# Transformer layer with experts on one core: opening rearranged, softmax division on ScalarE, unread products in the routing

## The chip, the cores and the metric

The kernel runs on one core of one Trainium2 chip. The metric is the time of one execution on the device in microseconds (us); lower is better. The core's engines are TensorE (PE, matmuls and transposes), VectorE (DVE), ScalarE (ACT), GpSimd (POOL) and SyncE (SP, which here only issues DMAs). Each works through its own instructions in order; semaphores join them.

## The reference, cut to what matters

One layer on 256 tokens of width 1024, in float32, then a final norm:

```
x = x + (gate_a * gla(...) @ w_proj_a + gate_b * sgu(...) @ w_proj_b) @ w_mix_out    # from p = rmsnorm(x) @ w_in
x = x + cross_attn(rmsnorm(x), rmsnorm(mem), w_xq, w_xk, w_xv, w_xo)               # 4 heads of 256, 256 memory rows
x = x + moe(rmsnorm(x))                                                             # 32 experts, top 4, w_e1 1024x2048, w_e2 1024x1024
return rmsnorm(x)
```

Three places matter here. In `gla`, the decay is `log_sigmoid(a_low @ w_a2 + b_a) / 16`, where `a_low` is a product of the normed `x` with 16 columns of `w_in`, and it is summed along the tokens of each chunk of 64 (a cumulative sum). In `cross_attn`, `p = softmax(q k^T / 16)` for each head, and then `p @ v`. In `moe`, each token takes its top 4 of 32 logits, and every expert's two weight matrices (12.6 MB for each expert, 403 MB in all) are read from memory.

## The kernel before

**Stages.** The first part works through 21 weight pieces of 512 columns (`PIECES`, L62), each loaded in two halves of 1 MB into 4 raw slots (`load_half`, L346). The order of the pieces is that of the stages: qk, v, r, sv, u, the gates, the projections, the memory keys, the mixing product, the memory values, the queries (xq), the attention output (xo). Then come the routing and the loop over 32 experts, 4 of them unrolled ahead of a loop with a trip count computed on the chip.

**Split weights.** Each half of a piece is split into a high and a low part in float32r: ScalarE copies it to the high part (`high_part`, L545, its copy is L549), GpSimd subtracts (`low_part`, L462, L466). TensorE then makes three products for each block: high by high, high by low and low by high (`PART_PRODUCTS`, L1257). Three slots hold split halves; a slot is free when TensorE has used the half in it (`split_used`, L279). A raw slot is free when the low part has been made, and SyncE waits for that ahead of each further load (L349).

**Order.** Everything is written out by hand as one list for each engine. Groups of TensorE results are given the 8 PSUM banks in turn (`GROUPS`, L76); `filled` and `emptied` are the semaphores of a bank. ScalarE's list interleaves `high_parts(...)` with its own work, so a wait on ScalarE also delays the high parts that stand behind it.

**Opening.** SyncE loads `x`, then 16 columns for the decay (`wa`), `wa2`, the router's bias, four halves, `mem` and smaller tensors (L376 to L392). ScalarE and VectorE sum the squares of `x`. VectorE scales the rows (`scale_rows`, L803, L808) and TensorE transposes them (group `xT`, L1248). `scaled_T` (L825) applies the gain and splits into high and low: VectorE makes the high parts of `xT00` and `xT10` and all low parts, ScalarE the high parts of `xT01` and `xT11`. GpSimd splits `wa` (L490, L492) ahead of `low_part(0)`. TensorE then makes `aL` (L1339, the 16 columns), the q and k groups (L1314), `la` (L1348), and the products of v, r and sv (L1270). GpSimd masks `w_sgu` (L496) between `low_part(1)` and `low_part(2)`. From `la` a chain leads over VectorE (L859, L860), ScalarE (L589 to L593), VectorE (L866, the scans L871) back to ScalarE (`cum_made`, L595), which waits there ahead of `high_parts("sv", 1)`.

**Attention.** `scores(h)` (L1459) fills bank `sc{h}`; VectorE takes the row maximum (L1038) and multiplies it by -1/16 (L1041); ScalarE's `soft(h)` (L690) makes the exponentials and their sums; VectorE takes the reciprocal (L1046) and multiplies (L1048); TensorE transposes (`probs_T`), VectorE copies, and `attend(h)` (L1476) multiplies with the values. Heads 0 and 1 go first, then 2 and 3. After `ao3`, the last group of `attend`, SyncE issues the second expert chunk (L413, L414) and, in order, all others (L415 on).

**Routing and experts.** `route(t)` (L1091) makes the top 4 and the mask of 128 tokens, TensorE counts (L1532), `place(t)` (L1110) makes the places, and TensorE gathers the rows of expert 0 (L1546). Each expert then needs 6 chunks of 2 MB, 4 of `w_e1` (L1620) and 2 of `w_e2` (L1656). There are 8 chunk slots, and two more pieces of space are used once.

Of the kernel before, what the change touches and what calls it, by code (L numbers as in the profile page):

```python
# [18 lines left out]
P = 128  # L19
# [66 lines left out]
HIGH_BY_SCALAR = ["xT01", "xT11", "memT01", "memT11", "oT0", "oT1", "sboT0", "sboT1", "mT00", "mT01", "mT10", "mT11", "hT01", "hT11",  # L86
                  "ao0", "ao1", "ao2", "ao3"]
HIGH_BY_VECTOR = ["xT00", "xT10", "memT00", "memT10", "hT00", "hT10"]
# [21 lines left out]
def layer_program(nc, a, out):  # L110
    with ExitStack() as ctx:
# [20 lines left out]
        with ExitStack() as early:  # L132
# [3 lines left out]
            wa_parts = early_sb("wa_parts", [P, 2, DC, RANK], F32R)  # L136
            wa = early_sb("wa", [P, DC, RANK])
            wa2 = early_sb("wa2", [RANK, 2 * P])
            aT = early_sb("aT", [RANK, T])
# [39 lines left out]
        def cut(v, *dims):  # L179
# [75 lines left out]
            consts_made zeros_made eps_made x1_ss x2_ss f_ss wsgu_masked x_sq x_std x_rstd x_normed mem_sq  # L255
            mem_std mem_rstd mem_normed z_abs z_exp z_ln logs_made cum_made cum_exp cum_neg_exp cum_diff
            rest_exp keys_made r_sig r_gate sv_stat sv_mv sv_std sv_rstd sv_g sv_normed o_sq o_ss o_std
            o_rstd o_made mixed x1_sq x1_std x1_rstd x1_normed s_max s_neg s_exp s_rec x2_sq x2_std x2_rstd
# [86 lines left out]
        def _(sp):  # L345
# [36 lines left out]
            sp.dma_start(router_bias[:], a["b_router"][0:1, :].to_broadcast([P, N_EXP])).then_inc(s["wr_in"], 16)  # L382
            load_half(0)
            load_half(1)
            load_half(2)
            load_half(3)
            sp.dma_start(side[:], a["mem"][0].rearrange("(t p) d -> p t d", p=P)).then_inc(s["mem_in"], 16)
# [66 lines left out]
        def _(pool):  # L454
# [47 lines left out]
        def _(sc):  # L502
# [74 lines left out]
            emptied(sc, "vecs")  # L577
            high_scaled("xT", 0, 1, hT, G_MIX)
# [94 lines left out]

            high_scaled("hT", 0, 1, hT, G_X)
# [8 lines left out]
            copy_out("xq0", side_T[:, 0:2, :])  # L683
            copy_out("xq1", side_T[:, 2:4, :])
            high_parts("xo0", 0)

            def soft(h):
                sc.wait_ge(s["s_neg"], h + 1)
                for t in range(TT):
                    A.activation(probs[:, h, t, :], bank(f"sc{h}")[:, t * T:(t + 1) * T], ACT.Exp, scale=XDH ** -0.5,  # L690
                                 bias=stat[:, 40 + 2 * h + t:41 + 2 * h + t],
                                 accum_out=stat[:, 48 + 2 * h + t:49 + 2 * h + t]).then_inc(s["s_exp"], 1)

            soft(0)
            soft(1)
            high_parts("xo0", 1)
            copy_out("xq2", side_T[:, 4:6, :])
            copy_out("xq3", side_T[:, 6:8, :])
# [80 lines left out]
        def _(ve):  # L779
# [453 lines left out]
        def _(pe):  # L1233
# [100 lines left out]
            for half in range(2):  # L1334
                for t in range(TT):
                    emptied(pe, f"xT{t}{half}")
# [353 lines left out]
```

## Time and profile before

| | |
|---|---|
| median of 3 runs (lowest, highest) | 1239.55 us (1237.33, 1239.66) |
| the profiled execution's own time | 1240.13 us |
| its span in the profile | 1238.4 us |
| TensorE busy | 1163.7 us (94%) |
| VectorE, ScalarE, GpSimd busy | 345.8, 277.7 and 206.6 us |
| main DMA queue | 452.84 MB, 89.0% of the span of 16 engines |
| TensorE's granted clock over the execution | 0.993 |

The span runs from the first to the last recorded instruction; the execution's own time is 1.73 us longer. A busy share is an average over stages with different limits, so the busy 94% of TensorE does not say that TensorE sets the end.

### The profile page before, as it was taken

The page shows a single profiled execution, that of the slowest core. Times are in us where ns is not written, and L with a number is a line of the kernel's source. Part 1 is how long each engine was busy: PE and PEld are TensorE (multiplying, and loading weights), DVE is VectorE, ACT ScalarE, POOL GpSimd, SP SyncE. Part 2 cuts the span into 40 slices and gives each one's busy share as a digit, 9 for nine tenths or more (in the row PEclk, how much of TensorE's full clock was granted, in tenths as well). Part 3 has the DMA queues.
Part 4 walks back from the last instruction along what each step waited for, and adds up shares of the span by engine and source line. Part 5 has one row for each costly group of instructions (what it writes and reads, how often), then busy time and mean ns, then how long its engine had stood idle before and what let it go on. Part 6 is the DMA issues. An engine that isn't in the chain of part 4 may idle for free.

```text
span 1238.4 us, 13684 instructions
## 1 busy us (share of the span) xinstructions
PE 1163.7 (94%) x5560; PEld 543.2 (44%) x5560; DVE 345.8 (28%) x671; ACT 277.7 (22%) x391; POOL 206.6 (17%) x66
## 2 busy tenths in 40 slices
PE   7999999999999999999999999999999999999996
PEld 6788898987333333333333333333333333333332
DVE  3843183154122222222222222222222222222222
ACT  5554445533111111111111111111111111111112
POOL 7876777841000000000000000000000000000000
PEclk9899999999999999999999999999999999999999
DMA  9564555539999999999999999999999999999994
GB/s 314 171 203 136 175 183 193 194 116 412 395 386 418 430 427 428 429 427 430 425 430 430 428 429 426 430 429 428 430 426 430 429 428 430 426 430 430 427 430 204
DMA packets 54055, 453.24 MB, mean 366 GB/s; under 512 B 6326, under 2 KB 6892, under 8 KB 29324
## 3 DMA queue, kind: packets, MB, share of 16 engines
q1 hardware_dynamic: 53952, 452.84, 89.0%
q8 instruction: 20, 0.33, 0.1%
q14 instruction: 7, 0.06, 0.0%
q10 hardware_dynamic: 76, 0.02, 0.0%
HBM read 451.79 MB, written 1.05 MB: 366 GB/s over the span
## 4 chain that ended last, share of the span: by engine, by line
PE 72%; DMA 14%; DVE 10%; issue 2%; ACT 2%; POOL 0%; DVEq 0%; SPq 0%; ACTq 0%
PE ps L1620 29%; PE ps L1656 15%; PE ps L1270 11%; DMA raw<-in_w_e 8%; DMA late<-in_w_e 5%; PE ps L1599 4%; PE ps L1314 4%; DVE shared L1218 2%; DVE shared L1215 2%; DVE shared L1212 2%; PE ps L1608 1%; PE ps L1645 1%; PE ps L1430 1%; DVE shared L1213 1%; ACT shared L755 1%
## 5 line engine op out<-in xcount | busy, mean ns | idle before, releaser
L1620 PE MATMUL ps<-late,shared 128*64 128x512 f32 x1248 | 278.7, 596 | 4.1 <-DMA late<-in_w_e 3.4
L466 POOL TENSOR_TENSOR pairs<-raw,pairs 128x2048 fp32r<-128x2048 f32 x42 | 197.4, 4710 | 77.0 <-ACT pairs L549 76.9
L1188 DVE TENSOR_TENSOR rows<-ps,rows 128x512 f32<-128x512 f32 x128 | 79.4, 683 | 414.0 <-PE ps L1599 414.0
L1620 PEld LDWEIGHTS ps<-late,shared 128*64 128x64 f32 x1248 | 85.6, 137 | 181.4 <-issue 171.4
L1656 PE MATMUL ps<-late,shared 128*64 128x512 f32 x640 | 142.6, 596 | 6.5 <-ACT shared L755 6.5
L749 ACT ACTIVATE shared<-shared 128x512 f32<-128x512 f32 x32 | 20.1, 629 | 538.2 <-DVE shared L1212 538.2
L1270 PE MATMUL ps<-pairs,hT 128*128 128x512 f32 x576 | 136.5, 397 | 3.0 <-POOL pairs L466 3.0
L1270 PEld LDWEIGHTS ps<-pairs,hT 128*128 128x128 f32 x576 | 109.4, 191 | 26.9 <-POOL pairs L466 3.4
L1620 PE MATMUL ps<-raw,shared 128*64 128x512 f32 x528 | 119.0, 596 | 2.1 <-DMA raw<-in_w_e 2.1
L1212 DVE TENSOR_SCALAR shared<-ps 128x512 f32<-128x512 f32 x32 | 22.1, 691 | 293.5 <-PE ps L1620 293.5
L549 ACT ACTIVATE pairs<-raw 128x2048 fp32r<-128x2048 f32 x42 | 80.2, 1915 | 68.0 <-PE ps L1270 38.7
L1656 PEld LDWEIGHTS ps<-late,shared 128*64 128x64 f32 x640 | 44.1, 137 | 89.7 <-issue 81.4
L1620 PEld LDWEIGHTS ps<-raw,shared 128*64 128x64 f32 x528 | 36.2, 137 | 78.3 <-issue 72.9
L759 ACT ACTIVATE shared<-ps 128x512 f32<-128x512 f32 x32 | 19.1, 597 | 214.8 <-PE ps L1656 214.8
L1546 PE MATMUL ps<-normed,shared 128*64 128x512 f32 x264 | 65.0, 613 | 0.7 <-DVE shared L1120 0.7
L1599 PE MATMUL ps<-shared 64*128 64x512 f32 x256 | 63.6, 615 | 0.7 <-ACT shared L759 0.7
L1620 PE MATMUL ps<-shared 128*64 128x512 f32 x272 | 61.8, 596 | 1.8 <-DMA shared<-in_w_e 1.8
L1656 PE MATMUL ps<-raw,shared 128*64 128x512 f32 x240 | 53.2, 595 | 1.8 <-ACT shared L755 1.8
L1645 PE MATMUL ps<-ident,shared 128*128 128x128 f32 x128 | 21.0, 287 | 31.0 <-DVE shared L1218 31.0
L736 ACT ACTIVATE shared<-ps 128x512 f32<-128x512 f32 x33 | 35.7, 1083 | 21.6 <-PE ps L1546 21.6
L1599 PEld LDWEIGHTS ps<-shared 64*128 64x128 f32 x256 | 22.1, 186 | 41.6 <-issue 40.1
L1645 PEld LDWEIGHTS ps<-ident,shared 128*128 128x128 f32 x128 | 13.4, 140 | 59.2 <-DVE shared L1218 59.2
(211 smaller groups left out, 894.8 us busy)
## 6 DMA issues: line engine op xcount, KB each, us to landing
late<-in_w_e SPq DMA_DIRECT2D x118, 2048.0 KB, 24.6
raw<-in_w_e SPq DMA_DIRECT2D x48, 2048.0 KB, 24.2
shared<-in_w_e SPq DMA_DIRECT2D x25, 2048.0 KB, 23.7
raw<-in_w_in SPq DMA_DIRECT2D x18, 1024.0 KB, 5.2
raw<-in_w_xk SPq DMA_DIRECT2D x4, 1024.0 KB, 5.6
raw<-in_w_mix_out SPq DMA_DIRECT2D x4, 1024.0 KB, 5.0
raw<-in_w_xv SPq DMA_DIRECT2D x4, 1024.0 KB, 5.3
raw<-in_w_xq SPq DMA_DIRECT2D x4, 1024.0 KB, 5.0
```

The costliest lines, as they stand in the source:

```text
L466: g.tensor_tensor(low, raw_half(m), high, ALU.subtract).then_inc(s["low_made"], 1)
L549: A.activation(pair(m)[:, 0].rearrange("p c n -> p (c n)"), raw_half(m), ACT.Copy).then_inc(s["high_made"], 1)
L736: A.activation(by_part, in_rows, ACT.Copy).then_inc(s["gather_copied"], 1)
L1188: V.tensor_tensor(rows[:, t, c], ps[:, SCATTER_BANKS[k], :], rows[:, t, c], ALU.add).then_inc(s[f"y_added{k}"], 1)
L1212: V.tensor_scalar(glu, ps[:, HIDDEN_BANKS[0], :], LIMIT, None, ALU.min).then_inc(s["glu_made"], 1)
L1270: last = M.matmul(bank(group), lhs[:, a, half * (DC // 2) + c, t * P:(t + 1) * P], w[:, b, c, :], start=first, stop=final, skip_group_chec ...
L1314: last = M.matmul(bank(group)[:, i * T:(i + 1) * T], w[:, b, c, f * P:(f + 1) * P], rhs[:, a, half * (DC // 2) + c, :], start=first, stop= ...
L1546: last = M.matmul(ps[64 * j:64 * j + 64, GATHER_BANK, :], take[:, t, :], normed[:, t, j * HALF:(j + 1) * HALF], start=t == 0, stop=t == 1, ...
L1599: M.matmul(ps[:, SCATTER_BANKS[k], :], putT[q, t, :], y_rows[q, :], start=k not in with_bias, stop=True, skip_group_check=True).then_inc(s ...
L1620: last = M.matmul(ps[64 * j:64 * j + 64, HIDDEN_BANKS[h], :], xeT[:, c % 2 * W1_SUB + part, j0:j0 + SLOTS], w[:, h * D + j * HALF:h * D + ...
L1645: last = M.transpose(ps[:, PUT_BANK, q * P:(q + 1) * P], act[:, q * P:(q + 1) * P], ident[:])
L1656: last = M.matmul(ps[64 * j:64 * j + 64, Y_BANK, :], actT[:, part, c * SLOTS:(c + 1) * SLOTS], w[:, j * HALF:(j + 1) * HALF], start=c + pa ...
```

## The change

The change has four parts.

1. **SyncE's order of loads.** The first two weight halves are issued ahead of `wa` and `wa2` (which is now loaded twice, onto 32 partitions); the router's bias comes after the fourth half.
2. **The opening.** The rows of `x` are no longer scaled. VectorE makes two diagonal matrices of the inverse norms, and TensorE multiplies blocks of raw `x` by them, which transposes and scales at once. ScalarE makes the high part of `xT10` too, ahead of the other two. `wa` is split by VectorE, behind all of `scaled_T("xT", ...)`. TensorE's order becomes: the q and k groups, in which all high by high products of a half come first, then the products with the low part of `x`, and those with the low part of the weights last; then `aL`, now 16 products with 32 columns at once; then the first half of `v0`; then `la`; then the rest of v.
3. **The softmax.** The scale of 1/16 moves into the copy of the queries; the reduction delivers the negated maximum, so L1041 goes; and ScalarE multiplies the probabilities by the reciprocal, two instructions for each head, in place of VectorE's L1048.
4. **Unread products.** `idle_products(n)` issues n products of `ones_r` with 512 columns of `b1_parts` into the bank of `gT`, which nobody reads before `gT` is written anew: 2 behind the first counts, 6 behind `logits(1, 1)`, 2 behind the second counts, 2 ahead of and 2 behind the first `gather_T`.

The core of the diff:

```diff
-HIGH_BY_SCALAR = ["xT01", "xT11", ...
+HIGH_BY_SCALAR = ["xT10", "xT01", "xT11", ...
-HIGH_BY_VECTOR = ["xT00", "xT10", ...
+HIGH_BY_VECTOR = ["xT00", ...
 # SyncE
+            load_half(0)
+            load_half(1)
             sp.dma_start(wa[:], ...)
-            sp.dma_start(wa2[:], a["gla_w_a2"][0]).then_inc(s["wa2_in"], 16)
-            sp.dma_start(router_bias[:], ...)
-            load_half(0)
-            load_half(1)
+            for part in range(2):
+                sp.dma_start(wa2[part * RANK:(part + 1) * RANK, :], a["gla_w_a2"][0]).then_inc(s["wa2_in"], 16)
             load_half(2)
             load_half(3)
+            sp.dma_start(router_bias[:], ...)
 # GpSimd
-            pool.wait_ge(s["wa_in"], 16)
-            g.tensor_copy(wa_parts[:, 0], wa[:]).then_inc(s["wa_split"], 1)
-            pool.wait_ge(s["wa_split"], 1)
-            g.tensor_tensor(wa_parts[:, 1], wa[:], wa_parts[:, 0], ALU.subtract).then_inc(s["wa_split"], 1)
 # ScalarE
             high_parts("qk", 0)
             emptied(sc, "vecs")
+            high_scaled("xT", 1, 0, hT, G_MIX)
             high_scaled("xT", 0, 1, hT, G_MIX)
             high_scaled("xT", 1, 1, hT, G_MIX)
...
+            def queries(h):
+                filled(sc, f"xq{h}")
+                A.activation(side_T[:, 2 * h:2 * h + 2, :], bank(f"xq{h}").rearrange("p (a b) -> p a b", a=2), ACT.Copy,
+                             scale=XDH ** -0.5).then_inc(bank_emptied[bank_of(f"xq{h}")], 1)
             def soft(h):
-                sc.wait_ge(s["s_neg"], h + 1)
+                sc.wait_ge(s["s_max"], h + 1)
...
+            def normalise(h):
+                sc.wait_ge(s["s_rec"], h + 1)
+                for t in range(TT):
+                    last = A.activation(probs[:, h, t, :], probs[:, h, t, :], ACT.Copy,
+                                        scale=stat[:, 32 + 2 * h + t:33 + 2 * h + t])
+                last.then_inc(bank_emptied[bank_of(f"sc{h}")], 1)
             soft(0)
             soft(1)
+            normalise(0)
+            normalise(1)
             high_parts("xo0", 1)
...
             soft(2)
             soft(3)
+            normalise(2)
+            normalise(3)
 # VectorE
-            inv(N_X + 4, 2, "x_std", "x_rstd")
-            scale_rows(normed, rows, N_X + 4, "x_rstd", "x_normed")
             filled(ve, "vecs")
             V.tensor_copy(vecs[:], bank("vecs")[:, 0:38]).then_inc(bank_emptied[bank_of("vecs")], 1)
+            inv(N_X + 4, 2, "x_std", "x_rstd")
+            ve.wait_ge(s["x_rstd"], 1)
+            ve.wait_ge(s["ident_made"], 2)
+            for t in range(TT):
+                V.tensor_scalar(normed[:, t, 0:P], ident[:], stat[:, N_X + 4 + t:N_X + 5 + t], None, ALU.mult).then_inc(
+                    s["diag_made"], 1)
             emptied(ve, "vecs")
             for k in range(2):
                 for t in range(TT):
                     scaled_T("xT", t, k, hT, G_MIX)
+            ve.wait_ge(s["wa_in"], 16)
+            V.tensor_copy(wa_parts[:, :, 0, :], wa[:]).then_inc(s["wa_split"], 1)
+            ve.wait_ge(s["wa_split"], 1)
+            V.tensor_tensor(wa_parts[:, :, 1, :], wa[:], wa_parts[:, :, 0, :], ALU.subtract).then_inc(s["wa_split"], 1)
...
-                                AX, ALU.max).then_inc(s["s_max"], 1)
-                ve.wait_ge(s["s_max"], h + 1)
-                V.tensor_scalar(stat[:, 40 + 2 * h:42 + 2 * h], stat[:, 32 + 2 * h:34 + 2 * h], -(XDH ** -0.5), None,
-                                ALU.mult).then_inc(s["s_neg"], 1)
+                                AX, ALU.max, negate=True).then_inc(s["s_max"], 1)
...
-                V.tensor_tensor(probs[:, h], probs[:, h],
-                                stat[:, 32 + 2 * h:34 + 2 * h].unsqueeze(2).to_broadcast([P, TT, T]),
-                                ALU.mult).then_inc(bank_emptied[bank_of(f"sc{h}")], 1)
 # TensorE, opening
+            for k in range(2):
+                for t in range(TT):
+                    pe.wait_ge(s["diag_made"], t + 1)
+                    start_group(f"xT{t}{k}")
+                    for i in range(4):
+                        c = slice((4 * k + i) * P, (4 * k + i + 1) * P)
+                        last = M.matmul(bank(f"xT{t}{k}")[:, i * P:(i + 1) * P], rows[:, t, c], normed[:, t, 0:P],
+                                        start=True, stop=True)
+                    end_group(last, f"xT{t}{k}")
+            def x_high_made(half):
+                if half == 0:
+                    pe.wait_ge(s["high_by_vector"], HIGH_BY_VECTOR.index("xT00") + 1)
+                    pe.wait_ge(s["high_by_scalar"], HIGH_BY_SCALAR.index("xT10") + 1)
+                else:
+                    pe.wait_ge(s["high_by_scalar"], HIGH_BY_SCALAR.index("xT11") + 1)
+            for half in range(2):
+                w = pair(2 * PIECES.index("qk") + half)
+                for b, a in PART_PRODUCTS:
+                    if a + b == 0:
+                        pe.wait_ge(s["high_made"], half + 1)
+                        x_high_made(half)
+                    elif a == 1:
+                        for t in range(TT):
+                            emptied(pe, f"xT{t}{half}")
+                    else:
+                        has_half("qk", half)
+                    for n, group in enumerate(["q", "k"]):
...
             pe.wait_ge(s["wa_split"], 2)
             start_group("aL")
+            for a in range(2):
+                for c in range(DC):
+                    last = M.matmul(bank("aL")[0:2 * RANK, 0:T], wa_parts[:, c].rearrange("p b r -> p (b r)"), hT[:, a, c, :],
+                                    start=a + c == 0, stop=a == 1 and c == DC - 1)
             end_group(last, "aL")
-            for half in range(2):
-                features_half(["q", "k"], "qk", half, hT)
+            has_half("v", 0)
+            rows_half("v0", hT, "v", 0, 0)
             emptied(pe, "aL")
-            pe.wait_ge(s["wa2_in"], 16)
+            pe.wait_ge(s["wa2_in"], 32)
             start_group("la")
...
+            rows_half("v1", hT, "v", 0, 1).then_inc(s["first_half_used"], 1)
+            has_half("v", 1)
+            for t in range(TT):
+                rows_half(f"v{t}", hT, "v", 1, t)
 # TensorE, routing
+            def idle_products(n):
+                for _ in range(n):
+                    M.matmul(bank("gT"), ones_r[:], b1_parts[:, 0:HALF], start=True, stop=True, skip_group_check=True)
...
             count("pos1", 1, ones_r, 0, False, False)
+            pe.wait_ge(s["b1_split"], 1)
+            start_group("gT")
+            idle_products(2)
             raw_rows_T(1, 1)
...
             gather_rows(0)
             logits(1, 1)
+            idle_products(6)
             pe.wait_ge(s["mask_made"], 2)
             count("pos1", 0, upper_r, 1, False, False)
             end_group(count("pos1", 1, ones_r, 1, False, True), "pos1")
+            idle_products(2)
...
                 if step_is_first and k == 0:
+                    idle_products(2)
                     gather_T(1)
+                    idle_products(2)
```

## Rows read from the trace of the kernel before

**Rows 1.** Busy time by stretch: start:end, length, engines' busy us (instructions), PEclk, DMA share, GB/s.

```profile
334.00:346.00 12.00, 12.00 (x52) 3.83 (x50) 0.83 (x2) 0.60 (x1) 0.00 (x0) 1.00 0.83 317
...
420.00:460.00 40.00, 38.78 (x178) 13.03 (x176) 6.45 (x13) 5.58 (x9) 0.00 (x0) 1.00 1.01 427
```

**Rows 2.** Chain that ended last, late in the experts: start us, us, what.

```profile
1178.81 33.41 DMA raw<-in_w_e
```

**Rows 3.** The same chain in the opening.

```profile
13.19 4.76 PE ps L1339 x24
17.95 11.51 PE ps L1314 x96
...
36.41 9.96 DVE shared L871 x2
...
69.89 10.92 PE ps L1270 x48
```

**Rows 4.** Timeline of the opening: start us, us, engine line op, out<-in, [idle before <-releaser].

```profile
10.61 1.91 ACT L549 ACTIVATE pairs<-raw 128x2048 fp32r<-128x2048 f32 x1 [3.33 <-DMA raw<-in_w_in]
...
24.51 0.63 POOL L496 TENSOR_SCALAR_AFFINE_SELECT shared<-shared 128x512 f32<-128x512 f32 x1 [2.75 <-DMA shared<-in_sgu_w]
25.11 9.19 POOL L466 TENSOR_TENSOR pairs<-raw,pairs 128x2048 fp32r<-128x2048 f32 x2
...
29.39 1.12 PE L1348 MATMUL ps<-aT,wa 16*128 16x256 f32 x4
...
31.35 0.15 DVE L784 RECIPROCAL stat<-stat 128x2 f32<-128x2 f32 x1
31.54 3.04 DVE L808 TENSOR_SCALAR side<-side,stat 128x512 f32<-128x512 f32 x1
...
33.33 1.91 ACT L549 ACTIVATE pairs<-raw 128x2048 fp32r<-128x2048 f32 x1
...
35.32 5.53 POOL L466 TENSOR_TENSOR pairs<-raw,pairs 128x2048 fp32r<-128x2048 f32 x1 [1.02 <-ACT pairs L549]
...
55.52 13.93 PE L1270 MATMUL ps<-pairs,hT 128*128 128x512 f32 x48 [3.00 <-POOL pairs L466]
```

**Rows 5.** The chain again: float32 products and transposes of 128 columns.

```profile
80.81 1.78 PE ps L1361 x16
...
288.89 0.44 PE ps L1248 x4
```

**Rows 6.** Timeline of the attention, heads 2 and 3.

```profile
261.98 0.69 DVE L1038 TENSOR_REDUCE stat<-ps 128x2 f32<-128x512 f32 x1 [0.88 <-PE ps L1459]
261.99 4.52 POOL L466 TENSOR_TENSOR pairs<-raw,pairs 128x2048 fp32r<-128x2048 f32 x1
262.70 3.83 DVE L1041 TENSOR_SCALAR stat<-stat 128x2 f32<-128x2 f32 x1
263.50 3.62 PE L1476 MATMUL ps<-shared 128*128 128x256 f32 x16
...
266.57 0.47 ACT L690 ACTIVATE shared<-ps,stat 128x256 f32<-128x256 f32 x1 [4.80 <-DVE stat L1041]
...
268.56 0.66 PE L1248 MATMUL ps<-ident,shared 128*128 128x128 f32 x4 [1.45 <-DVE shared L1048]
...
270.30 4.97 PE L1476 MATMUL ps<-shared 128*128 128x256 f32 x16
```

**Rows 7.** Busy time by stretch, at the end of the attention and in the routing.

```profile
270.00:274.00 4.00, 4.00 (x14) 3.33 (x13) 1.90 (x4) 0.42 (x1) 0.00 (x0) 0.62 0.00 0
...
306.00:310.00 4.00, 3.03 (x8) 1.13 (x8) 3.31 (x19) 1.91 (x2) 0.00 (x0) 0.64 1.01 430
```

**Rows 8.** Timeline of the routing.

```profile
306.30 0.28 PE L1532 MATMUL ps<-mask,upper_r 128*128 128x32 f32 x1 [1.70 <-DVE mask L1107]
...
307.36 1.97 PE L1546 MATMUL ps<-normed,shared 128*64 128x512 f32 x4 [0.67 <-DVE shared L1120]
...
311.86 3.65 PE L1620 MATMUL ps<-late,shared 128*64 128x512 f32 x16 [0.69 <-ACT shared L740]
```

More of the change, by code:

```diff
@@ L682, in _ @@
             high_parts("xq1", 1)
[L683 to L684 removed]
+            queries(0)
+            queries(1)
             high_parts("xo0", 0)
             def soft(h):
[L688 removed]
+                sc.wait_ge(s["s_max"], h + 1)
                 for t in range(TT):
[L690 to L691 removed]
+                    A.activation(probs[:, h, t, :], bank(f"sc{h}")[:, t * T:(t + 1) * T], ACT.Exp,
+                                 bias=stat[:, 32 + 2 * h + t:33 + 2 * h + t],
                                  accum_out=stat[:, 48 + 2 * h + t:49 + 2 * h + t]).then_inc(s["s_exp"], 1)
+            def normalise(h):
[4 more added lines that the diff above has]
+                last.then_inc(bank_emptied[bank_of(f"sc{h}")], 1)
             soft(0)
             soft(1)
+            normalise(0)
+            normalise(1)
             high_parts("xo0", 1)
[L697 to L698 removed]
+            queries(2)
+            queries(3)
             high_parts("xo1", 0)
@@ L1059, in _ @@
                 row_max(h + 1)
-                normalise(h)
-                normalise(h + 1)
+                sum_inverse(h)
+                sum_inverse(h + 1)
                 probs_turned(h)
@@ L1328, in _ @@
             transposes("vecs", [(vec_rows[:], P)])
-            for g in TN:
-                t, k = int(g[0]), int(g[1])
-                rows_T("xT", t, k, normed, "x_normed", 2 * t + k + 1)
+            for k in range(2):
[7 more added lines that the diff above has]
+                    end_group(last, f"xT{t}{k}")
@@ new lines, in x_high_made @@
+            def x_high_made(half):
[16 more added lines that the diff above has]
+                    for n, group in enumerate(["q", "k"]):
+                        if half + a + b == 0:
+                            start_group(group)
+                        for i in range(2):
+                            f = 2 * n + i
+                            for c in range(DC // 2):
+                                last = M.matmul(bank(group)[:, i * T:(i + 1) * T], w[:, b, c, f * P:(f + 1) * P],
+                                                hT[:, a, half * (DC // 2) + c, :], start=half + i + a + b + c == 0,
+                                                stop=half == 1 and i == 1 and b == 1 and c == DC // 2 - 1,
+                                                skip_group_check=True)
+                        if half == 1 and b == 1:
+                            end_group(last, group)
+                if half == 0:
+                    last.then_inc(s["first_half_used"], 1)
@@ L1332, in _ @@
             pe.wait_ge(s["wa_split"], 2)
             start_group("aL")
-            for half in range(2):
-                for t in range(TT):
-                    emptied(pe, f"xT{t}{half}")
-                for b, a in PART_PRODUCTS:
-                    for c in range(half * (DC // 2), (half + 1) * (DC // 2)):
-                        last = M.matmul(bank("aL")[0:RANK, 0:T], wa_parts[:, b, c, :], hT[:, a, c, :],
-                                        start=half + a + b + c == 0, stop=half == 1 and b == 1 and c == DC - 1)
+            for a in range(2):
+                for c in range(DC):
+                    last = M.matmul(bank("aL")[0:2 * RANK, 0:T], wa_parts[:, c].rearrange("p b r -> p (b r)"), hT[:, a, c, :],
+                                    start=a + c == 0, stop=a == 1 and c == DC - 1)
@@ L1341, in _ @@
             end_group(last, "aL")
-            for half in range(2):
-                features_half(["q", "k"], "qk", half, hT)
+            has_half("v", 0)
+            rows_half("v0", hT, "v", 0, 0)
             emptied(pe, "aL")
-            pe.wait_ge(s["wa2_in"], 16)
+            pe.wait_ge(s["wa2_in"], 32)
             start_group("la")
@@ L1349, in _ @@
             end_group(last, "la")
-            for name in ("v", "r", "sv"):
+            rows_half("v1", hT, "v", 0, 1).then_inc(s["first_half_used"], 1)
+            has_half("v", 1)
+            for t in range(TT):
+                rows_half(f"v{t}", hT, "v", 1, t)
+            for name in ("r", "sv"):
                 row_products(name, "", hT, name)
```

21 lines of the change are left out of this document (10 added, 11 removed).

## The prediction, made before the changed kernel was run

> **What bounds the kernel now.** I read the busy time by stretch first. From 420 us on the DMA engines are fully busy at 427 GB/s [rows 1], and the chain of waits runs over transfers at the end: the last one takes 33.41 us and lands at 1212.22 [rows 2]. From there only a fixed tail is left, 1238.4 - 1212.2 = 26.2 us. So the experts are bound by memory, and what a change ahead of them is worth is what it brings forward the moment at which their transfers start in earnest. That moment is `ao3`: the last product of the attention ends at 270.30 + 4.97 = 275.27 [rows 6], SyncE waits for it, and in 270 to 274 the DMA engines moved nothing [rows 7]. A microsecond won ahead of 275.3 is a microsecond at the end. Behind it a microsecond on TensorE counts only as far as the DMA engines idle for want of free slots: 17% of the 12 us from 334 to 346, 2.0 us [rows 1].
>
> The chain of the opening comes next. TensorE waits there for a piece of work that hangs on the scans: two scans of 256 columns take 9.96 us [rows 3]. The timeline shows why. While GpSimd subtracts, some VectorE instructions stand still: the scaling at 31.54 took 3.04 us and ended at 34.58, just behind GpSimd at 25.11 + 9.19 = 34.30; the 128x2 multiply at 262.70 took 3.83 us and ended at 266.53, GpSimd at 266.51 [rows 4, 6]. A reciprocal at 31.35 took 0.15 us beside GpSimd, and a reduction out of PSUM 0.69 us [rows 4, 6]. The scans are two such held instructions. ScalarE waits for them ahead of the copies for sv, and so sv begins only at 55.52 and, after TensorE's wait of 3.0 us, 48 products take 13.93 instead of 10.92 us [rows 3, 4], another 3.0 us at half clock.
>
> **The opening, step by step.** Price of a product, full clock: 11.51 / 96 = 0.12 us for 256 columns, 10.92 / 48 = 0.228 for 512 [rows 3]. TensorE began cold: 24 products of 256 columns took 4.76 us, 0.20 each [rows 3].
>
> *Loads.* The first high part waited for its half until 10.61 [rows 4]. With the small loads behind it I take some 2 us less, bounds 0 and 4: ScalarE is done at 10.5.
>
> *x transposed.* The scaling of rows (4 instructions) goes; two 128x128 multiplies come, about 0.25 us each by the nearest row (a 128x512 one without a hold, 0.5). TensorE starts at 7.8 as before. But a float32 product of 128 columns costs 1.78 / 8 = 0.22 us against 0.44 / 4 = 0.11 for a transpose [rows 5] (the 16 records are 8 products, two each). Cold, I double it: 16 x 0.45 = 7.2 us, done at 15.0; at full clock from the middle on 13.5. I take 14.5. The transposes were done at 11.7, so this part costs 3 us; in exchange `aL` no longer stands ahead of q and k.
>
> *q and k.* 96 products, 11.5 us, from 14.5 or 15.2. ScalarE makes three high parts of x (3 x 1.1 us) ahead of the second half's, ready at 17.5, and GpSimd is through with that half's low part at 22; the new order asks for it only 3.8 us into that half, at 24. End 26.7. `aL` is 16 x 0.12 = 1.9 instead of 24 products: 28.6. VectorE's split of `wa` may be held by GpSimd until 22, and that is early enough.
>
> *v.* It needs the third low part. GpSimd starts that at 25.11, since the mask at 24.51 waits for its DMA [rows 4], and nothing in the change brings that DMA much forward (bounds 0 and 1.5 us). Ready at 29.7: v starts there and not at 30.4. So all that was won ahead of it is lost in a wait of 1 to 2 us, and it's `la` that is later now: half of `v0` (12 x 0.228 = 2.7 us) comes first, `la` from 32.5 to 33.6 instead of 29.4 to 30.5 [rows 4].
>
> *The chain behind `la`.* Three us later, and here is the gain. In the trace of before VectorE was held at 31.54, so the scan came at 36.41, just behind GpSimd's start at 35.32 [rows 3, 4]. Now the additions end at 34.5, GpSimd has been idle since 34.3, and it starts again only when ScalarE has made absolute value, exponential, logarithm (31.46 to 33.33, 1.9 us) and a high part (1.91): 34.5 + 3.8 = 38.4. VectorE needs 4 x 0.5 us for the scaling, 0.7 for the logs after 36.5, and two free scans. What one costs unheld no row shows; both ended 0.55 us behind GpSimd, which I take. The second starts at 37.8, ahead of 38.4. Bounds for both together: 1.1 and 9.96 us. ScalarE is through at 41.5 instead of 48, the low part for sv is made behind the others at 52.3, before TensorE asks.
>
> *TensorE.* v ends at 33.6 + 2.7 + 5.5 = 41.8. r waits for its low part, 38.4 + 4.6 = 43.0: a new wait of 1.2 us. r ends at 54.0, sv runs without a wait at full clock to 64.9. Before it was 55.52 + 13.93 = 69.45. **4.5 us won**, bounds -6 (below) and 6.5. Behind that TensorE is busy without long waits up to the attention, and the gain is carried on.
>
> The Trainium skill says (SBUF — State Buffer, "SBUF: two separate sides") that VectorE and GpSimd share a pair of ports, taken for a whole instruction by whoever starts first; by that rule the scans are free or held for 5 us each by a margin of 0.6 us, and the trace agrees with the holds above. It also says (FP8 and Floating Point Precision, "TensorE Precision Notes") that true float32 takes four passes; four times the cold transposes of 0.23 us would be 15 us for x instead of 7, and this is a rival below, against which the 0.22 us of rows 5 speaks.
>
> **The attention.** Heads 0 and 1: ScalarE gets 4 copies of 128x256, at most 0.47 each [rows 6], 1.5 to 1.9 us, while TensorE still has query products to do; the copy of `xq3` moves by 0.1 to 0.5 us, and the scores of head 3 come 1.8 us after those of head 2. Cost 0. Heads 2 and 3: the 3.83 us go [rows 6]. Maximum 262.67; ScalarE's two softmaxes to 263.6 and, after head 3's maximum at 264.4, to 265.4; divisions to 266.3 and 267.3. TensorE finishes the first two `attend` at 263.50 + 3.62 = 267.12 and goes straight on: transposes to 268.0, copy at 268.3, two `attend` at 0.45 for each of 8 products, end 271.95 against 275.27. **3.3 us won**, of which 1.35 is the clock (4.97 against 3.62 at a granted 0.62 [rows 6, 7]). Bounds 2.0, if the clock falls all the same, and 3.8. Being one stream of work, these expert loads all move with it.
>
> **The routing.** TensorE waits 1.70 and 0.67 us, then four gather products take 1.97 us at a granted 0.64 [rows 7, 8]. 6 products are 1.4 us, 2 are 0.46: each set fits its wait if the clock is full. The clock then stays up: gather 1.0 us sooner, ScalarE's two copies and the transposes behind it too, and expert 0's first product comes at 310.75, not 311.86 [rows 8]. **1.1 us won**, as much of it as DMA idleness covers (2.0 us), so all. If the clock falls anyhow each product costs 0.49 (1.97 / 4), and the last six delay by about 2 us: bounds -2 and +1.2.
>
> **Sum.** 4.5 + 3.3 + 1.1 = 8.9. The profiled execution: 1240.13 - 8.9 = 1231.2; it lay 0.6 above the median, so 1230.7.
>
> **The rivals.**
> - *Waits in the opening take the clock down* (2 us ahead of v, 1.2 ahead of r). For it: the 3.0 us of waiting ahead of 55.52 did so [rows 4]. Against: gaps of about 1 us in the experts don't. Half of v or r at half clock costs 2.7 to 3: opening 1.5, time 1233.7. Chance 0.18.
> - *The unread products come in a cold clock*, -2 in place of +1.1: 1233.8. Chance 0.12.
> - *`la` behind `v0` is the mistake* (slower). Its place is TensorE's queue between `aL` and r. The clock falls ahead of v, so half of `v0` takes 5.5 us and `la` ends at 37.3; if VectorE's chain then slips 0.6 us or more, GpSimd starts first and holds both scans (to 47.2 and 52.4), sv starts at 61.2 and, cold, ends 75.1, 5.7 us later than before. 1239.55 + 5.7 - 3.3 - 1.1 = 1240.9. For it: before, the same chain was caught. Against: VectorE now finds GpSimd idle. Chance 0.07.
> - *Float32 in four full passes*: x is ready at 23, q and k end at 34.5, v starts at 36.5 and sv ends about 2 us later than before; 1239.55 + 2 - 4.4 = 1237.2. Chance 0.03.
> - *Nothing moves*: the transfers are hidden behind something else, such as slots freed in another order. 1239.5. Against: the idle DMA in 270 to 274. Chance 0.04.
> - *More than forecast*: mask and third low part 1.5 us earlier, at no cost: 1228.5. Chance 0.10.
>
> The forecast itself has the remaining 0.46. Its own range is 1229 to 1233; with the two dearer cases and half of the rest 1227.5 to 1237.3. A measurement of this kernel tells 0.2% (2.5 us) from no change. Faster 0.87, same 0.07 (the case of nothing, part of the slower one and of the passes), slower 0.06.
>
> **What would show it.** In the changed profile: the scans at 0.55 us each; sv directly behind r with 48 products in 10.9 us; v at 29 to 30; the last `attend` near 267.5 with a granted clock of 1.0; four gather products in 1.0 us; expert transfers from `ao3` on without a gap, and a smaller one some 60 us behind it. Scans of 5 us, or a clock of 0.5 in v or r, would make the forecast wrong, and so would a last transfer that lands at 1212.

## The result and the profile after

The changed kernel takes 1235.12 us (median of 6 executions, 1232.3 to 1237.45) and the kernel before, run beside it, 1238.18 (1235.54 to 1239.66). The ratio is 0.9973, with a 95% interval of 0.9961 to 0.9985: 3.1 us faster. A second comparison, of 12 executions with 35, gives 1234.83 against 1238.55, ratio 0.9971 (0.9962 to 0.9981). The forecast was a gain of 8.9 us and a time of 1230.7; the gain is a third of the forecast. The time lies outside the forecast's own range (1229 to 1233) and inside the wider one that counts the dearer cases (1227.5 to 1237.3).

The first thing to see is which execution was profiled. The profiled one of the changed kernel took 1232.3 us, the shortest of its six; the profiled one of before took 1240.13, and only one of the 35 executions of the second comparison took longer. The two profiles stand 7.8 us apart, the medians 3.1.

| | before | after |
|---|---|---|
| profiled execution, its span | 1240.13, 1238.4 us | 1232.3, 1230.4 us |
| granted clock in it | 0.993 | 0.998 |
| granted clock, mean of the timed executions (before: the 96 of the experiments below) | 0.9953 | 0.9972 |
| `ao3` ends | 275.27 us | 267.85 us |
| expert 0's first chunk of products ends | 315.51 us | 307.30 us |
| last transfer lands | 1212.22 us | 1204.17 us |

The engines' busy time in the profile after: TensorE's is 2.9 us shorter than before although 14 unread products were added.

```profile
span 1230.4 us, 13734 instructions
...
PE 1160.8 (94%) x5582; PEld 542.7 (44%) x5582; DVE 334.1 (27%) x662; ACT 282.9 (23%) x403; POOL 204.2 (17%) x64
```

Busy time by stretch, after; the columns are those of [rows 1], and the third number from the end is the clock. The first two lines answer [rows 7], the last answers [rows 1]: the clock is whole in the routing, and the DMA engines idle for 4% of the 12 us instead of 17%.

```profile
302.00:306.00 4.00, 3.70 (x19) 1.61 (x20) 1.73 (x11) 0.85 (x2) 0.00 (x0) 1.00 0.98 414
306.00:310.00 4.00, 4.00 (x22) 1.18 (x18) 0.41 (x1) 0.00 (x0) 0.00 (x0) 1.00 1.03 442
334.00:346.00 12.00, 12.00 (x52) 4.10 (x54) 2.48 (x4) 0.00 (x0) 0.00 (x0) 1.00 0.96 366
```

The chain that ended last, after; it answers [rows 2, 3]. The opening now hangs on one transfer (the tensor `w_sgu`, issued at 13.40), then on GpSimd, which makes the low part for v behind the mask; the scans are gone from the chain, and sv follows r without a wait: the 96 products of both take 22.06 us, 11.03 for each 48.

```profile
13.40 10.89 DMA shared<-in_sgu_w
24.29 0.06 issue
24.35 0.64 POOL shared L493
24.99 4.57 POOL pairs L467
29.56 0.04 issue
29.60 3.00 PE ps L1285 x12
32.60 1.07 PE ps L1399 x4
...
36.48 1.91 ACT pairs L546
...
38.46 4.61 POOL pairs L467
43.07 0.04 issue
43.11 22.06 PE ps L1285 x96
...
1170.78 33.39 DMA raw<-in_w_e
```

The timeline, after, for [rows 4, 6 and 8]: scaling and scans without a hold, the divisions on ScalarE, the last `attend` without a fall of the clock, the gather, expert 0's first products. The line at 38.65 is one VectorE instruction that is held, behind the scans.

```profile
9.02 5.97 PE L1350 MATMUL ps<-normed,rows 128*128 128x128 f32 x32 [0.69 <-DVE normed L867]
...
34.68 1.68 DVE L822 TENSOR_SCALAR side<-side,stat 128x512 f32<-128x512 f32 x4
...
37.34 1.27 DVE L893 TENSOR_TENSOR_SCAN shared<-scan_keep,shared 128x256 f32<-128x256 f32 x2
38.65 4.96 DVE L897 TENSOR_TENSOR shared<-shared 128x512 f32<-128x512 f32 x1
...
261.07 1.70 ACT L700 ACTIVATE shared<-shared,stat 128x256 f32<-128x256 f32 x4
...
264.13 3.72 PE L1531 MATMUL ps<-shared 128*128 128x256 f32 x16 [0.41 <-DVE shared L827]
...
300.02 1.08 PE L1609 MATMUL ps<-normed,shared 128*64 128x512 f32 x4
...
303.65 3.65 PE L1687 MATMUL ps<-late,shared 128*64 128x512 f32 x16 [0.22 <-ACT shared L754]
```

So this one execution does almost all that was forecast. The question of the experiments is why the typical one does not.

### The profile page after: what moved, and what is told of

The parts are those of the page before. It is cut to its first block, busy times and chain, and to the rows that moved or that the text cites. A ratio compares the mean times of both kernels' runs of the same rounds, so it can differ in the third digit from the quotient of the medians.

```text
span 1230.4 us, 13734 instructions
## 1 busy us (share of the span) xinstructions
PE 1160.8 (94%) x5582; PEld 542.7 (44%) x5582; DVE 334.1 (27%) x662; ACT 282.9 (23%) x403; POOL 204.2 (17%) x64
## 3 DMA queue, kind: packets, MB, share of 16 engines
HBM read 451.81 MB, written 1.05 MB: 368 GB/s over the span
## 4 chain that ended last, share of the span: by engine, by line
PE 72%; DMA 14%; DVE 8%; issue 2%; ACT 2%; SPq 1%; POOL 1%; DVEq 0%; ACTq 0%
PE ps L1687 30%; PE ps L1723 16%; PE ps L1285 12%; DMA raw<-in_w_e 8%; DMA late<-in_w_e 5%; PE ps L1664 4%; PE ps L1329 3%; DVE shared L1233 2%; DVE shared L1230 2%; DVE shared L1227 2%; PE ps L1712 1%; PE ps L1485 1%; PE ps L1673 1%; DVE shared L1228 1%; ACT shared L769 1%
```

## The experiments

All ratios are against the kernel before, run on the same chip in turns: 1238.55 us (35 executions), 1238.94 (35) and 1237.92 (14) in the three sets. "Clock" is the granted clock over an execution, as a mean over the timed ones.

| kernel | median us | ratio (95%) | clock |
|---|---|---|---|
| e1 whole again | 1234.83 | 0.9971 (0.9962, 0.9981) | 0.9972 |
| e2 opening | 1237.86 | 0.9998 (0.9988, 1.0008) | 0.9956 |
| e3 softmax | 1238.82 | 1.0004 (0.9995, 1.0013) | 0.9933 |
| e4 unread products | 1237.66 | 0.9993 (0.9984, 1.0002) | 0.9964 |
| e5 before again | 1239.46 | 1.0003 (0.9993, 1.0013) | 0.9948 |
| e6 softmax, products | 1235.6 | 0.9974 (0.9965, 0.9983) | 0.9968 |
| e7 opening, products | 1235.76 | 0.9981 (0.997, 0.9993) | 0.9972 |
| e8 opening, softmax | 1237.25 | 0.9988 (0.9974, 1.0002) | 0.9943 |
| e9 whole, waits filled | 1233.77 | 0.9963 (0.9949, 0.9978) | 0.9984 |
| e10 whole, mask later | 1231.02 | 0.9939 (0.9924, 0.9954) | 0.9983 |
| e11 e10, r filled | 1230.95 | 0.9938 (0.9923, 0.9953) | 0.998 |
| e12 e6, sv filled | 1234.31 | 0.9973 (0.996, 0.9986) | 0.9982 |

### The same two kernels once more (e1, e5)

No edit: e1 is the changed kernel and e5 the one before, profiled and timed again. What was expected of e1:

> The changed kernel once more, unaltered. In its profiled execution the span was 1230.4 us and every step of the opening, the attention and the routing lay within 0.5 us of the forecast; its six runs ranged from 1232.3 to 1237.45 with granted clocks from 0.998 down to 0.996, and the one profiled was the fastest of them. Theory 'clock': in most executions TensorE's clock falls in the new waits ahead of v (1.2 us) or r (1.1 us) of the opening, each fall costing 1.5 to 3 us; then a second profile is likely to show half clock there, a time of 1234 to 1236, a mean clock of 0.997 or less, and over the runs time and clock go together at about 2.5 us per 0.002. Theory 'memory': the stages ahead of the experts are as forecast in every execution and the experts' transfers run at a rate that differs from execution to execution; then ao3 is at 267.9 in any profile and the distance from there to the end varies.

What was expected of e5:

> The kernel before, unaltered, profiled once more, since its first profiled execution (1240.13) lay near the slow end of 35 timed ones (1235.79 to 1240.56, median 1238.55, granted clock 0.993 to 0.997). Theory 'clock phase': what differs between executions is how long TensorE's clock stays down after the waits at sv, at the end of the attention and in the routing; a second profile gives a shorter half-clock stretch in at least one of the three, and the time from the end of expert 0's first chunk to the last transfer's landing is again 896.6 to 897.2 us, as in all six profiles so far. Theory 'memory': that last distance differs by more than 1 us.

The times repeat, and the profiles differ from the first ones in one thing. In e1 the clock falls in the wait ahead of v (stretch, then chain of e1):

```profile
30.00:34.00 4.00, 3.87 (x10) 3.06 (x11) 0.00 (x0) 0.00 (x0) 4.00 (x2) 0.57 0.69 214
```

```profile
30.14 4.61 PE ps L1285 x12
```

12 products take 4.61 us instead of 3.00, r starts at 45.24 instead of 43.11, and the last transfer lands at 1205.98 instead of 1204.17. In e5 sv's products lose less to the clock, and it does not fall at the end of the attention as it did before (timeline of e5):

```profile
55.32 12.80 PE L1270 MATMUL ps<-pairs,hT 128*128 128x512 f32 x48 [3.41 <-POOL pairs L466]
...
261.38 3.83 DVE L1041 TENSOR_SCALAR stat<-stat 128x2 f32<-128x2 f32 x1
...
268.76 3.72 PE L1476 MATMUL ps<-shared 128*128 128x256 f32 x16
```

The hold of 3.83 us is there again, but the last `attend` takes 3.72 us where [rows 6] have 4.97. The same instructions behind the same waits run at full clock in one execution and at half, wholly or in part, in another. From the stretches of each profile I added up (1 - granted clock) x length. The sums come close to one, two or three times 1.7 us:

| lost to the clock, us | opening | attention | routing |
|---|---|---|---|
| before, e5 | 3.42, 1.72 | 1.72, 0 | 1.70, 1.70 |
| after, e1 | 0, 1.70 | 0, 0 | 0, 0 |
| e2 opening | 0 | 0 | 1.70 |
| e3 softmax | 1.70 | 0 | 5.12 |
| e4 products | 1.70 | 1.72 | 0 |
| e6 softmax, products | 0 | 0 | 0 |
| e7 opening, products | 0 | 1.72 | 0 |
| e8 opening, softmax | 3.40 | 0 | 5.12 |
| e9 to e12 | 0 | 0 | 0 |

The first profile of before, on which the forecast was made, shows 6.84 us lost; e5 shows 3.42. Counted over the profiles: the clock fell at sv in four of the five with the old opening unfilled (not in e6), at the end of the attention in three of the five with the old softmax (before, e4, e7) and in none of nine with the new, and in the routing in all five without the unread products and in none of nine with them.

### Each part alone (e2, e3, e4)

e2 has the parts 1 and 2 of the change, e3 has part 3, e4 has part 4, each with nothing of the others. Their cores:

```diff
 # e2
+                    for i in range(4):
+                        last = M.matmul(bank(f"xT{t}{k}")[:, i * P:(i + 1) * P], rows[:, t, c], normed[:, t, 0:P], ...
 # e3
+                    last = A.activation(probs[:, h, t, :], probs[:, h, t, :], ACT.Copy, scale=...
 # e4
+            idle_products(6)
```

> Only the rearranged opening (order of loads, diagonal matrices, order of q/k, aL, v0, la). Theory 'clock': as the clock falls in the two waits in some executions, the gain over the kernel before is 0 to 2 us in the median, with a spread of several us. The forecast's own arithmetic says 4.5 us in every execution: sv ends at 65.2 and the last attend at 270.8. Theory 'memory': 4.5 us in the median.

> Only the softmax change (scale in the copy of the queries, negated maximum, division on ScalarE). Both theories: 3.3 us (the last attend ends at 272.0), no new wait on TensorE. If the gain is under 1.5 us, neither holds, and what is won ahead of the expert transfers is not worth a microsecond each.

> Only the unread products in the routing. Theory 'clock': 1.1 us where the clock holds; if the clock falls in some executions all the same, around 0 in the median. In its profile expert 0's first product comes at 310.75, or at 312 to 314 with half clock. If the transfers are bound by memory from ao3 on without a gap, nothing.

Measured, by the ratios: 0.2 us faster, 0.5 slower and 0.9 faster, none of which can be told from no change; the 3.3 us that both theories expected of the softmax did not come. The parts add up to 0.6 us, and the whole gives 3.1 to 3.7. The softmax alone does bring `ao3` forward, to 270.81 from 272.48 in e5, and gives it back in the routing. Stretches of e3, then its timeline:

```profile
302.00:306.00 4.00, 3.33 (x8) 1.25 (x8) 3.21 (x19) 1.71 (x2) 0.00 (x0) 0.50 1.01 434
306.00:310.00 4.00, 3.30 (x11) 1.34 (x12) 0.98 (x5) 0.89 (x2) 0.00 (x0) 0.50 1.01 430
...
334.00:346.00 12.00, 12.00 (x50) 3.91 (x48) 2.48 (x4) 0.60 (x1) 0.00 (x0) 1.00 0.74 274
```

```profile
30.87 8.99 DVE L824 TENSOR_SCALAR side<-side,stat 128x512 f32<-128x512 f32 x4
...
39.78 5.09 DVE L882 SCALAR_TENSOR_TENSOR shared<-shared 128x512 f32<-128x512 f32 x1
...
44.90 1.27 DVE L887 TENSOR_TENSOR_SCAN shared<-scan_keep,shared 128x256 f32<-128x256 f32 x2
...
308.14 5.49 PE L1629 MATMUL ps<-late,shared 128*64 128x512 f32 x16 [0.69 <-ACT shared L756]
```

The clock stays at half right through the routing and into expert 0's first products, which take 5.49 us (3.65 at full clock). From `ao3` to the end of this chunk it is 42.82 us here and 40.42 in e5. The DMA engines idle 26% of the 12 us from 334 to 346: the loss reaches the end through free slots that come later. The profile of e8, with the same softmax and no products, has the same fall; e6, with both, has none. The clock of the timed executions says the same: 0.9933 for e3 is the lowest of all kernels.

Across all 14 profiles the landing of the last transfer follows the end of expert 0's first chunk of products by 896.6 to 897.6 us (before 1212.22 - 315.51 = 896.7, after 1204.17 - 307.30 = 896.9, e3 1210.78 - 313.63 = 897.2). Behind `ao3` it comes by 936.0 (e1) to 940.0 us (e3). So the routing counts in full, not only up to the 2.0 us of idleness in [rows 1].

### Two parts at a time (e6, e7, e8)

Part 3 with 4, parts 1 and 2 with 4, and parts 1 and 2 with 3. There is no further edit.

> The softmax change together with the unread products, opening as before. Softmax alone gave 0 in the median; its profile shows half clock from 302 to 313 us in the routing, which takes back some 2.6 us. Theory 'routing gives it back': with the products the clock holds and both are paid, 3 to 4.5 us faster than before (1234 to 1235.5), expert 0's first product at about 306.5, a mean clock of 0.996 to 0.997. Theory 'gain ahead of ao3 is worth nothing because of the transfers': 1237.7, as the products alone.

> The new opening with the unread products, softmax as before. If the opening has a gain of its own that the routing takes back too, 1235.5 to 1236.5 (products 0.9, opening 1 to 2); if the opening is worth nothing, 1237.7.

> The whole change without the unread products. Theory 'routing gives it back': ao3 is as early as in the whole change (268 to 270) but the routing runs at half clock for a large part, and the time is 1237 to 1238.5, some 3 us over the whole change: the products, worth 0.9 alone, are worth 3 here. Theory 'parts add up': 1235.5 to 1236, the products worth 0.9 here as well.

The unread products are worth 0.9 us alone (e4), 3.7 us on top of the softmax (0.9974 against 1.0004), 2.1 on top of the opening (0.9981 against 0.9998) and 2.1 on top of both (0.9971 against 0.9988). The softmax is worth nothing alone, and 2.3 us with the products there (e6 against e4). The opening is worth nothing alone, 1.5 us on the products (e7 against e4) and 0.4 on softmax and products (e1 against e6), which is below what these intervals tell. By the intervals a pair difference is uncertain by 1.5 to 2.1 us; the 3.7 and the 2.3 are beyond that, both values of 2.1 about at it. The profile of e6 is the one of the old opening, unfilled, in which sv's products run at full clock:

```profile
55.62 11.18 PE L1279 MATMUL ps<-pairs,hT 128*128 128x512 f32 x48 [3.35 <-POOL pairs L466]
```

e8 also shows the new opening at its worst (timeline, then stretch of e8):

```profile
26.17 0.64 POOL L493 TENSOR_SCALAR_AFFINE_SELECT shared<-shared 128x512 f32<-128x512 f32 x1 [3.54 <-DMA shared<-in_sgu_w]
...
31.36 5.49 PE L1285 MATMUL ps<-pairs,hT 128*128 128x512 f32 x12 [3.18 <-POOL pairs L467]
```

```profile
306.00:310.00 4.00, 3.30 (x10) 1.51 (x10) 2.25 (x12) 1.68 (x2) 0.00 (x0) 0.50 0.98 422
```

The transfer of `w_sgu` lets the mask start 1.8 us later than in the profile of after; v waits 3.18 us for the low part behind the mask, and runs at half clock. In the six profiles of the new opening with the mask ahead the mask starts between 23.91 and 26.17 us; v's wait is 0.50 to 3.18 us in five of them, and what is left of it beside the products in the sixth (e9, below) 0.27.

### The waits of the opening filled (e9, e12)

The same kind of unread products, into banks of groups that start directly behind them: in e9 (the whole change) 5 ahead of v and 4 ahead of r, in e12 (e6 with it) 14 ahead of sv in the old opening.

```diff
+            def fill_wait(group, n):
+                start_group(group)
+                for _ in range(n):
+                    M.matmul(bank(group), ones_r[:], hT[:, 0, 0:2, :]..., start=True, stop=True, skip_group_check=True)
...
+            fill_wait("v0", 5)
             has_half("v", 0)
```

> The whole change with 5 more unread products in the wait ahead of v and 4 in the wait ahead of r. Theory 'clock': the clock falls there in part of the executions (profiles so far: no fall, 1.7 us lost, 3.4 us lost), on average about 1 us a run; filled, the clock no longer falls, median 1233.5 to 1234.2 against 1234.8 of the whole change, scatter smaller, mean clock 0.998 instead of 0.9972. Rival 'the opening has no gain for another reason': 1234.8 again or more, by what the fillers delay.

> The opening of before, with softmax change and unread products, and 14 more unread products in the 3.4 us wait ahead of sv. Theory 'clock': the old opening lost 1.7 us there in most executions (four of six profiles with it, twice that in one, nothing in one); filled, 1234 to 1234.6 instead of 1235.6. That would make one line of fillers worth as much as the whole rearrangement of the opening (1234.8). Rival 'the rearrangement wins by shorter steps': 1235.6, no change.

Timeline of e9, then of e12 (where sv then starts at 55.49, as in the old opening ever):

```profile
28.67 1.33 PE L1344 MATMUL ps<-hT,ones_r 128*128 128x512 f32 x5
30.27 3.03 PE L1285 MATMUL ps<-pairs,hT 128*128 128x512 f32 x12 [0.27 <-POOL pairs L467]
```

```profile
51.84 3.33 PE L1338 MATMUL ps<-hT,ones_r 128*128 128x512 f32 x14
```

In all 7 timed executions of e9 and in 7 of 8 of e12 the clock is at 0.998 or above; of the whole change that holds for 3 of 12, of before for none of 35. By the ratios e9 is 1.0 us faster than e1 and e12 0.1 us faster than e6. Neither is beyond the intervals; the first agrees with what an execution of the whole change loses to the clock beyond one of e9, (0.9984 - 0.9972) x 1235 = 1.5 us. Filling the wait at sv goes with a whole clock and brings no time that can be measured; e12, with the old opening, is also not to be told from the whole change (0.9973 against 0.9971).

### The mask behind v's low parts (e10, e11)

```diff
             low_part(1)
+            low_part(2)
+            low_part(3)
             pool.wait_ge(s["wsgu_in"], 16)
...
-            for m in range(2, HALVES):
+            for m in range(4, HALVES):
                 low_part(m)
```

e10 is the whole change with this; e11 is e10 with 4 unread products ahead of r.

> The whole change with GpSimd's mask of w_sgu behind low parts 2 and 3 instead of ahead of them. Both of v's low parts are then ready before TensorE asks (27.4 us against 28.4), so v starts 1.2 us earlier without a wait; only the wait ahead of r is left. 1.2 us of step plus what of the clock's falls belonged to the wait ahead of v (up to 1 us): 1232.8 to 1233.6. If the gain of the opening isn't passed on to the end at all: 1234.8.

> The same with 4 unread products in the wait ahead of r that is left. Theory 'clock': nearly all executions at the full clock, 1232.3 to 1233, scatter under 1 us (standard deviation now 1.3 for the whole change). Rival: as e10.

Timeline of e10: `x` is transposed by 13.98, v starts at 27.20 without a wait, GpSimd makes the mask while v runs, and r follows 2.5 us sooner than in the profile of after.

```profile
8.56 5.42 PE L1352 MATMUL ps<-normed,rows 128*128 128x128 f32 x32 [0.68 <-DVE normed L869]
...
27.20 2.91 PE L1287 MATMUL ps<-pairs,hT 128*128 128x512 f32 x12
...
31.22 0.63 POOL L495 TENSOR_SCALAR_AFFINE_SELECT shared<-shared 128x512 f32<-128x512 f32 x1
...
40.61 22.06 PE L1287 MATMUL ps<-pairs,hT 128*128 128x512 f32 x96 [1.06 <-POOL pairs L467]
```

e10 takes 1231.02 us, 0.9939 of the time before, and is the best kernel here together with e11 (0.9938): by the ratios 7.6 us below the kernel before and 4.0 below the whole change. The second of these is uncertain by 2.2 us, and 1.2 to 2.2 had been expected. `ao3` ends at 265.34, 2.5 us ahead of after. Not all of that is the mask's: 1.0 us stands ahead of it, since `x` is transposed by 13.98 here (14.01 in e11), 14.99 in after and 14.45 to 16.29 in the six profiles with the mask ahead, and the edit doesn't touch that part. What the edit takes away is v's wait, 1.6 us on average in the five of those profiles that have it unfilled, and with it 1.4 us of clock (0.9983 against 0.9972), which fell in none of the 6 timed executions. That makes 3.0 of the 4.0 us; whether the rest is scatter no run tells. So a wait for one small transfer in GpSimd's queue cost the typical execution of the whole change about as much as its planned parts had won. The wait ahead of r, 1.06 us, has no effect that can be measured (e11 against e10), and its 1.05 to 1.06 us came with a full clock in all six profiles that have it unfilled.

## Why the prediction was wrong, point by point

**What bounds the kernel: right, with one condition wrong.** The experts are bound by memory, and what is won ahead of them arrives at the end. But the moment that counts is the end of expert 0's first products, not `ao3`, and a loss in the routing counts in full. For the 1.1 us that was put there this changes nothing; it is why the loss in e3 is paid.

**The opening's timing: right to 0.5 us in the profile of after.** Forecast and profile of after: `x` transposed at 14.5 and 15.0; v at 29.7 and 29.60; `la` 32.5 to 33.6 and 32.53 to 33.67; the low part for r done at 43.0 and 43.07; sv's end at 64.9 and 65.17. v's start hangs on the mask's transfer, though, and lies between 29.16 and 31.36 in the six profiles with the mask ahead. A scan takes about 0.64 us unheld, not 0.55. The Trainium skill's rule (SBUF — State Buffer, "SBUF: two separate sides") that whichever of VectorE and GpSimd starts first keeps the shared ports for its whole instruction agrees with the trace: the second scan had begun before GpSimd started at 38.46 and was not held, and the 128x512 product of VectorE behind it took 4.96 us (0.69 in e3, where GpSimd was idle). One link of the argument does not carry, though: in e3, with the old opening, the scans are free too (1.27 us at 44.90), but the scaling and the logs ahead of them are held instead, and sv starts at 55.32 as ever. It is the whole row of scaling, logs and scans that now runs unheld, and not the scans alone that count.

**The opening's gain: wrong in the clock's part.** 3.0 of the 4.5 us were the half clock of sv's products. This is 13.93 us for 48 products in the profile of before, 12.80 in e5 and 11.18 in e6, all three behind a wait of 3.0 to 3.5 us. Without the clock sv ends at about 66.8 (e6) before and 65.17 after: 1.6 us, as forecast. The new waits ahead of v then take some of the clock back, as the rival "waits in the opening take the clock down" had it: it had 0.18, and e1 and e8 show it (0.57 of the full clock in v in e1, which the prediction had named as a sign against it); after, e2 and e7 don't.

**The softmax: the mechanism right, the size half.** From the start of the last scores to `ao3` it is 15.22 us before, 13.76 in e5, and 12.08 in e6 and after: 1.7 us without the clock, where 1.95 was forecast; the 1.35 for the clock were there to win in one of the two profiles of before, and in three of the five with the old softmax. And alone the part brings nothing: what followed in the routing was not in the working.

**The unread products: right that they keep the clock up, wrong in the account.** Where they are, the routing has no fall in any of the nine profiles; the rival of cold products did not come. From `ao3` to the end of expert 0's first chunk it is 39.4 us with them and, with the old softmax, 40.2 to 40.4 without, of which 1.7 is clock: they win 1.7 and cost 0.8, near the 1.1 forecast. In the interplay with the softmax they win more than twice as much, which was not forecast.

**The sum is where it failed, in its clock terms.** 5.4 of the 8.9 us were clock, at 3.0, 1.35 and 1.05, read off one execution and taken as always lost before and never lost after. The routing's 1.05 held. The opening's 3.0 did not: e3, e4 and e5 lose half of what before lost at sv (1.7 us against 3.42), e6 nothing, and e1 and e8 lose it ahead of v instead. The attention's 1.35 was there in three of five profiles. An execution of before loses (1 - 0.9953) x 1239 = 5.8 us on average, and one without any fall still 1.9 to 2.5 (0.998 to 0.9984, e9 to e12): 3.3 to 3.9 us were to be had. The whole change got 2.3 of them, since it loses 3.5. The remaining 3.5 us of the forecast came as 1.6 in the opening and 1.7 in the softmax, less 0.8 in the routing, and 0.2 us more lie between the last landing and the end of an execution (28.1 us in after and e1, 27.9 in before and e5); that makes 2.3, and 1.4 is what the 3.7 us of the second comparison leave beside the clock. The 0.9 us between them are within the uncertainty of that comparison, 1.2 us. With the clock's real share the same sum would have said 1238.55 - 2.3 - 2.3 = 1233.95; measured were 1234.83. The subtraction of 0.6 us at the end, to come from the profiled execution to the median, rested on three executions: the profiled one lay 1.6 us above the median of the 35.

**The other rivals.** `la` behind `v0` was no mistake: `la` ended 3.2 us later and VectorE found GpSimd idle. Float32 in full passes: 16 products took 5.97 us, 0.37 each, where a cold transpose took 0.23, a ratio of 1.6. The Trainium skill counts four passes for true float32 (FP8 and Floating Point Precision, "TensorE Precision Notes"). To make of them four times a transpose, 15 us, was the rival's own step, and the 5.97 us speak against that step, not against the count of passes.

**Open.** Why the clock stays down three times as long in the routing with the new softmax alone (5.12 us in e3 and e8 against 1.70 in before, e2 and e5), though the waits there are the same to 0.02 us, no run tells; only that the unread products take it away. Nor was it tried where the time behind the last landing comes from: it is 27.9 us in before, e4, e5 and e6, 28.2 in e3 and e12 and 28.1 to 28.5 in the eight profiles with the new opening.

## What to carry to other kernels

A half clock seen in one profile is a price with a frequency: read the mean granted clock of all executions, turn it into microseconds, and let no sum of clock terms exceed that. Judge a saving ahead of a stretch full of short waits together with what keeps TensorE busy in them; here neither the softmax nor the products measured anything alone, and together 3.2 us. And look in each engine's queue for a wait on a small late transfer in front of the work that the critical engine needs next: moving it was worth 4.0 us, uncertain by 2.2, where the whole change had won 3.7.

## What the runs showed of the hardware that was not expected

- The clock's losses by stage came close to multiples of 1.7 us (1.70 to 1.72, 3.40 to 3.42, 5.12), in 8 of 14 profiles. The kernel before had 6.84 us of them in one profile and 3.42 in the other, the changed one none and 1.70.
- Single gaps of 1.1 to 1.3 us on TensorE in the opening left the clock up (1.23 us ahead of v in after, 1.34 in e7, 1.06 ahead of r in six) and one of 1.77 us came with half clock (e1); the waits of 3.0 to 3.5 us ahead of sv came with a whole clock in e6 and with a fall in before, e3, e4 and e5.
- 9 unread products in the opening (1.33 + 1.07 us of TensorE) went with a clock of 0.998 or more in 7 of 7 executions and a spread of 1232.5 to 1235.2 us (e9), against 3 of 12 and 1232.4 to 1236.7 (e1).
- The mask, which hangs on the transfer of `w_sgu` (issued at 13.40 us in after), started between 23.9 and 26.2 us in six profiles of the same opening. v started 5.2 to 5.3 us behind the mask's start in each of them; in e10 and e11, with the mask behind v's low parts, it started at 27.20 and 27.23.
